# Stream-step kernel on eight cores: two weight blocks taken together behind each norm, with startup, transposes, and cache loads rearranged

## The chip, the cores and the metric

The kernel runs as one program on the eight cores of one Trainium2 chip. No core waits for another, and there is no exchange between them. The metric is device time in microseconds (us) of the slowest core. PE is TensorE, DVE is VectorE, ACT is ScalarE, POOL is GpSimd, SP is SyncE, which issues most DMAs.

## The reference, cut to what matters

A trunk of two layers works on a prompt of 1024 tokens and a second stream of 32 tokens, width 1024, all in float32:

```python
# layer 0 (even): S5 state-space mixer | sliding-window attention, side by side
h = rms_norm(x, norm_mix[0]); proj = h @ w_in_even          # u | q | k | v
x = x + concat([s5_mixer(u), swa_attention(q, k, v)]) @ w_out_even
# layer 1 (odd): gate_b, gate_c, z = split(h @ w_in_odd, 3)
x = x + (gate_b * causal_conv(gate_c * z)) @ w_out_odd
# both layers, after the mixer:
x = x + cross_attention(rms_norm(x, norm_xattn[l]), mem_k[l], mem_v[l], wq, wo)
x = x + conv_ffn(rms_norm(x, norm_ffn[l]), w_up, conv_w, w_down)   # width 2816, width-3 conv on the gate
y = rms_norm(x, norm_final)
```

`mem_k` and `mem_v` come from `mem_prompt @ xattn_wkv` for the prompt and from a cache for the short stream. The outputs are y and all new states, keys and values.

## The kernel before, in words

Each core owns 100 prompt positions and a part of 32 more (138 columns with a halo), and carries them through the whole trunk. Features lie on the partitions, in eight tiles of 128. Weights come as 244 blocks of 128 x 1024 floats (512 KB) through a ring of six slots, `W`. SP issues block n once PE has finished block n-6 (semaphore `w_used`). A float32 matmul is recorded as two records, so a block of eight matmuls shows as 16.

**The front.** The mixer's u projection needs all 1024 positions. It is done in four chunks c of columns (128, 320, 320, 354), with four resident weight tiles `WU` each: `inputs_u(c)`, 16 groups of eight matmuls, written (c, t) below. DVE multiplies each `WU` by the norm's gain before its first use (L381). ACT squares the chunk, POOL adds the eight squared tiles up (`summed(c)`, L1329 and L1332), PE adds over the partitions with one matmul against ones (L965, "the total"), ACT turns it into the reciprocal root RS. DVE then takes the group's result out of PSUM (`spread`, L417). The groups rotate over six PSUM banks, so (2, 2) has to wait for the `spread` of (1, 0), six groups before it.

Each engine runs its own program in order. `schedule()` writes one order of steps, from which PE and ACT take theirs:

squares 0, u 0, rstd 0, squares 1, u 1, squares 2, rstd 1, two memory blocks (`kv`), u 2, squares 3, rstd 2, two `kv`, u 3, rstd 3, project.

So ACT squares chunk 3 once it has copied out the two memory blocks ahead of u 2. DVE's order is written by hand: spread of (0, 0) and (0, 1), a chain of small operations on 128 x 16, spread of (0, 2) and (0, 3), 45 small operations (powers and angles, L460 to L474 and `cmul`, L386 to L391), spread of (1, 0) and (1, 1), 30 operations of `rotations`, spread of (1, 2) and (1, 3), and so on. POOL's is `summed(0)` to `summed(3)` with DMA issues between, and behind `summed(3)` the gain on the weight blocks k, v, q0 to q3 in the ring (L1349, each on 128 x 1024).

**The middle.** `transposes` (L1037) turns 32 tiles through two PSUM banks with ACT copying them out (L1535). Then come the five tiles of window attention (`scores`, `turned`, `values`), filled with `kv` blocks, and the scan on DVE.

**The rest.** There are six norms: x0, f0, c1, x1, f1, fin. In each, DVE adds three PSUM banks to X one after the other (L693) and multiplies by the gain into XG (L699: `xg0`, `xg1`, `xg2`, three, three and two feature tiles); ACT squares, POOL folds the squares (L1402, L1405), and PE makes the total (L1129). Behind the norm, `columns` (L851) multiplies a weight block by XG, feature tile by feature tile. The first block waits for `xg0`, `xg1`, `xg2` as it gets to tiles 0, 3 and 6; the total comes after it. The result is scaled with RSTD, which comes out of the total, as it leaves PSUM. In cross-attention the query blocks alternate over two banks (`query(j)` waits for the exit of j-2, L715). In the FFN the first four results have a bank each. `rows` (L859) and `closing_rows` (L874) are the output projections.

The cached memory keys and values of layer 1 (`KVA[1]`, `KVB[1]`: 4 MB) are loaded from POOL's queue: two of 1 MB before the norm x0, one of 1 MB at the first and one at the fifth `wo` block of layer 0.

## Time and profile before

| | |
|---|---|
| median of 3 runs | 675.16 us (673.65 to 675.6) |
| profiled execution, its own time | 675.92 us |
| its span, slowest core (core 7) | 673.9 us |
| spans of the eight cores | 663.9 to 673.9 us |
| PE busy | 651.0 us, 97% of the span |
| PE weight loads busy | 598.6 us, 89% |
| DVE, ACT, POOL busy | 338.7, 120.0, 106.5 us |
| DMA | 159.28 MB, mean 236 GB/s |

The span runs from the first to the last instruction of a core. The execution's own time is 2.0 us more than the span of its slowest core. PE counts as busy also where it works at half clock, and its ends are modelled, so small gaps show better in the row PEld, the weight loads.

### The profile page before, as it was taken

To read this page: it belongs to the slowest core of one execution; us is meant where nothing else is said; L and a number is where in the kernel's file an instruction comes from. 1 tells how busy PE (TensorE), PEld (TensorE's weight loads), DVE (VectorE), ACT (ScalarE), POOL (GpSimd) and SP (SyncE) were. 2 spreads that over 40 slices of the span, in tenths; PEclk is the share of its full clock that TensorE was granted. 3 is DMA by queue.
4 is the path that set the end of the run, shared out by engine and by line. 5 is a ranking of instruction groups with operands and counts; after the bars stand their busy time and mean duration, and the time that the engine had idled before them with its cause. 6 is when DMAs were issued, how large, how long until landed. Compare 5 with 4: busy or idle time off the path is not lost.

```text
span 673.9 us, 12330 instructions; the slowest of 8 cores (663.9 to 673.9 us)
## 1 busy us (share of the span) xinstructions
PE 651.0 (97%) x5038; PEld 598.6 (89%) x5038; DVE 338.7 (50%) x985; ACT 120.0 (18%) x363; POOL 106.5 (16%) x129
## 2 busy tenths in 40 slices
PE   7799999999999999997999999999999999999997
PEld 7577868777888899987999999999999899999996
DVE  3689977465799702512433333453345143444444
ACT  1412000433310023120211111110011221111112
POOL 1758423104780001001000000000000010000000
PEclk8799999999999999997999999999999999999999
DMA  8971279996447798839888888878897378889882
GB/s 233 305 225 48 83 232 251 148 283 214 135 115 216 252 308 242 272 99 291 263 289 284 283 284 283 281 248 287 281 286 239 104 253 284 291 287 303 282 304 87
DMA packets 49719, 159.28 MB, mean 236 GB/s; under 512 B 6656, under 2 KB 13328, under 8 KB 48528
## 3 DMA queue, kind: packets, MB, share of 16 engines
q1 hardware_dynamic: 40512, 136.26, 63.4%
q0 software_dynamic: 3280, 15.29, 9.1%
q10 hardware_dynamic: 5872, 6.96, 3.6%
q8 instruction: 40, 0.66, 0.4%
q14 instruction: 15, 0.12, 0.1%
HBM read 150.06 MB, written 9.35 MB: 237 GB/s over the span
## 4 chain that ended last, share of the span: by engine, by line
PE 88%; DMA 5%; DVE 2%; ACT 1%; POOL 1%; issue 1%; SPq 0%; ACTq 0%; POOLq 0%; DVEq 0%
PE PS L851 45%; PE PS L859 16%; PE PS L957 8%; PE PS L913 7%; DMA W<-in_w 3%; PE PS L874 2%; DMA WU<-in_w 2%; PE PS L1190 1%; PE PS L898 1%; PE PS L1152 1%; DVE X L693 1%; DVE XG L699 1%; PE PS L1049 1%; PE PS L1016 1%; PE PS L1129 1%
## 5 line engine op out<-in xcount | busy, mean ns | idle before, releaser
L851 PE MATMUL PS<-XG,W 128*128 128x136 f32 (+3 forms) x2048 | 248.0, 278 | 2.4 <-DVE XG L699 2.3
L851 PEld LDWEIGHTS PS<-XG,W 128*128 128x128 f32 x2048 | 241.2, 189 | 4.2 <-DVE XG L699 3.4
L859 PE MATMUL PS<-HID,W 128*128 128x136 f32 (+2 forms) x768 | 95.3, 277 | 0.0
L859 PEld LDWEIGHTS PS<-HID,W 128*128 128x128 f32 x768 | 91.2, 189 | 0.0
L773 DVE TENSOR_TENSOR G<-PS,RSTD 128x106 f32<-128x106 f32 (+1 forms) x44 | 11.7, 267 | 127.9 <-PE PS L851 122.5
L957 PE MATMUL PS<-XC,WU 128*128 128x320 f32 (+2 forms) x256 | 63.1, 408 | 3.1 <-DMA XC<-in_ctx 2.1
L957 PEld LDWEIGHTS PS<-XC,WU 128*128 128x128 f32 x256 | 46.8, 205 | 18.3 <-issue 4.2
L851 PE MATMUL PS<-MR,W 128*128 128x256 f32 x256 | 57.8, 382 | 0.0
L851 PEld LDWEIGHTS PS<-MR,W 128*128 128x128 f32 x256 | 47.9, 190 | 8.2 <-issue 1.2
L913 PE MATMUL PS<-W,MR 128*128 128x256 f32 x224 | 49.6, 381 | 0.0
L913 PEld LDWEIGHTS PS<-W,MR 128*128 128x128 f32 x224 | 42.2, 190 | 8.1 <-issue 2.5
L1631 ACT ACTIVATE STG<-G 128x2 f32<-128x2 f32 x52 | 10.8, 207 | 211.6 <-DVE G L756 211.6
L1402 POOL TENSOR_TENSOR SQ<-SQ 128x414 f32<-128x414 f32 (+2 forms) x5 | 4.5, 903 | 268.6 <-ACT SQ L1582 268.6
L762 DVE SCALAR_TENSOR_TENSOR TAP<-G,COL,TAP 128x138 f32<-128x138 f32 (+2 forms) x104 | 37.5, 360 | 3.7
L693 DVE TENSOR_TENSOR X<-X,PS 128x414 f32<-128x414 f32 (+7 forms) x18 | 9.5, 528 | 45.1 <-PE PS L874 43.2
L859 PE MATMUL PS<-XO,W 128*128 128x138 f32 (+1 forms) x192 | 22.8, 280 | 0.9 <-ACT XO L1624 0.9
L859 PEld LDWEIGHTS PS<-XO,W 128*128 128x128 f32 x192 | 22.4, 190 | 1.4 <-ACT XO L1624 1.4
L1332 POOL TENSOR_TENSOR ACC<-ACC,SQX 128x320 f32<-128x320 f32 (+2 forms) x28 | 22.2, 791 | 4.0 <-POOL ACC L1329 0.2
L1639 ACT ACTIVATE SG<-TAP 128x138 f32<-128x138 f32 (+1 forms) x44 | 14.0, 318 | 34.7 <-DVE TAP L762 34.7
L1582 ACT ACTIVATE SQ<-X 128x414 f32<-128x414 f32 (+7 forms) x18 | 9.1, 507 | 55.3 <-DVE X L697 41.5
L851 PE MATMUL PS<-XC,W 128*128 128x140 f32 (+1 forms) x96 | 17.8, 341 | 0.0
L851 PEld LDWEIGHTS PS<-XC,W 128*128 128x128 f32 x96 | 13.9, 189 | 3.6
(299 smaller groups left out, 709.7 us busy)
## 6 DMA issues: line engine op xcount, KB each, us to landing
W<-in_w SPq DMA_DIRECT2D x244, 512.0 KB, 5.6
KVB<-in_smemkv POOLq DMA_DIRECT2D x4, 1024.0 KB, 10.3
XC<-in_ctx SPq DMA_DIRECT2D x4, 640.0 KB, 15.4
scratch_uj<-UJ ACTq DMA_DIRECT2D x4, 532.0 KB, 12.1
UG<-scratch_uj POOLq DMA_DIRECT2D x8, 266.0 KB, 14.9
out_memkv<-KVS ACTq DMA_DIRECT2D x8, 256.0 KB, 8.4
TMR<-scratch_tm POOLq DMA_DIRECT2D x1, 2048.0 KB, 9.3
WU<-in_w SPq DMA_DIRECT2D x3, 512.0 KB, 10.0
```

Of the source, the lines that this page charges most:

```text
L693: dv.tensor_tensor(x, x, PS[:, b, 0:w * RW].rearrange("p (o t) -> p o t", o=w)[:, :, h:], ALU.add).then_inc(add[prev], 1)
L762: dv.scalar_tensor_tensor(out=TAP[:, e, h:], in0=g[:, j + h:j + ROW], scalar=col(wname, j * width + f), in1=TAP[:, e, h:], op0=ALU.mult, o ...
L773: dv.tensor_tensor(G[:, e, 2 + h:2 + AW], PS[:, 3 + e, h:AW], RSTD[:, h:AW], ALU.mult).then_inc(*v.next(f"ga{f}"))
L851: mm = pe.matmul(out, w[:, k * P:(k + 1) * P], rhs(k), start=k == 0, stop=k == KT - 1)
L859: mm = pe.matmul(acc(o, h), w[:, o * P:(o + 1) * P], x, start=first and o % 3 == 0, stop=closes is not None, skip_group_check=True)
L874: mm = pe.matmul(acc(o, h), w[:, o * P:(o + 1) * P], x, start=False, stop=w is wb, skip_group_check=True)
L913: mm = pe.matmul(PS[:, b, m * NMEM:(m + 1) * NMEM].rearrange("p (u c) -> p u c", u=2), MR[:, k, m * P:(m + 1) * P], both[:, :, k * P:(k + ...
L957: mm = pe.matmul(PS[:, (n + 2) % 6, 0:cols], WU[t][:, k * P:(k + 1) * P], XC[:, k, s0:s0 + cols], start=k == 0, stop=k == KT - 1)
L1332: pool.tensor_tensor(ACC[:, c % 2, 0:cols], ACC[:, c % 2, 0:cols], SQX[:, k % 4, 0:cols], ALU.add).then_inc(xsum, 1)
L1582: act.activation(SQ[:, 3 * b:3 * b + w, h:], X[:, 3 * b:3 * b + w, h:], ACT.Square).then_inc(*na[q].next(f"sq{b}"))
L1631: act.activation(STG[:, i, 0:2, o], G[:, e, AW:AW + 2], ACT.Copy).then_inc(*done.next(f"sa{o}"))
L1639: act.activation(SG[:, f % 2, h:], TAP[:, f % 2, h:], ACT.Silu).then_inc(*fa[l].next(f"silu{f}"))
```

## The change

1. **Two blocks behind each norm.** A new function `opening_columns` takes two weight blocks at once: feature tiles 0 to 2 of both, then 3 to 5 of both (six tiles of each), then the last two of each. It stands behind x0, f0, c1, x1 and f1. The norm's total comes after both.
2. **Startup.** The first chunk's XC loads go from SP's queue to the head of ACT's; GMIX goes the other way. POOL adds up chunk 0 before it issues the loads of C, B and D. The total of chunk 0 is made after group (1, 0), no longer after (0, 3).
3. **Transposes** go through four PSUM banks.
4. **Attention filler.** One `kv` block fewer ahead of `scores(1)`, and two behind `values(0)`.
5. **Cache loads.** KVB[0] comes in eight pieces of 256 KB, one after each of the memory blocks 22 to 29. KVA[1] and KVB[1] come in sixteen pieces of 256 KB, one per step f = 3 to 18 of the first FFN. POOL's folds for x0 and f0 stand ahead of them.

```diff
@@ schedule
-        s += kv(3 if i == 0 else 2 if i < NT else 1) + ([("values", i - 1)] if i else [])
+        s += kv(1 if i in (1, NT) else 2) + ([("values", i - 1)] if i else []) + kv(2 if i == 1 else 0)
@@ tensor
+            def opening_columns(opens, name_a, out_a, rhs_a, name_b, out_b, rhs_b):
+
+                wa, wb = weights(name_a), weights(name_b)
+                for k in (0, 3):
+                    for w, out, rhs in ((wa, out_a, rhs_a), (wb, out_b, rhs_b)):
+                        if w is wa:
+                            pe.wait_ge(*nv[opens].at(f"xg{k // 3}"))
+                        for j in range(k, k + 3):
+                            pe.matmul(out, w[:, j * P:(j + 1) * P], rhs(j), start=j == 0, stop=False)
+                pe.wait_ge(*nv[opens].at("xg2"))
+                for w, out, rhs in ((wa, out_a, rhs_a), (wb, out_b, rhs_b)):
+                    for j in (6, 7):
+                        mm = pe.matmul(out, w[:, j * P:(j + 1) * P], rhs(j), start=False, stop=j == 7)
+                    mm.then_inc(w_used, 1)
...
-                    if t == (3, 2, 1, 1)[c]:
...
+                    if (c, t) == (1, 0):
+                        chunk_total(0)
+                    if c and t == (0, 2, 1, 1)[c]:
+                        chunk_total(c)
...
-                            mm = pe.transpose(PS[:, 4 + n % 2, t * P:(t + 1) * P], (PR, PI)[ri][:, 4 * tq + t].rearrange("p i c -> p (i c)"), IDENT[:])
+                            mm = pe.transpose(PS[:, (4, 5, 2, 3)[n % 4], t * P:(t + 1) * P], (PR, PI)[ri][:, 4 * tq + t].rearrange("p i c -> p (i c)"), IDENT[:])
...
-                query(0)
+                opening_columns(q, ("wq", l, 0), PS[:, 3, h0:RW], xg(h0), ("wq", l, 1), PS[:, 4, h0:RW], xg(h0))
                 total(q, h0)
-                for j in (1, 2, 3):
+                for j in (2, 3):
@@ sync
+            sp.dma_start(GMIX[:], a["cols"][:, 0:KT]).then_inc(gain_ld, 16)
             sp.dma_start(WU[0][:, 0:4 * P], a["w"][0][:, 0:4 * P]).then_inc(wu_ld[0], 16)
-            context_at(0, 0)
             sp.dma_start(WU[0][:, 4 * P:], a["w"][0][:, 4 * P:]).then_inc(wu_ld[4], 16)
-            context_at(0, 1)
@@ gpsimd
-            pool.wait_ge(wu_ld[3], 16)
+            summed(0)
             for t, nm in ((CR, "c_re"), (CI, "c_im"), (BR, "b_re"), (BI, "b_im"), (DD, "d_diag")):
                 pool.dma_start(t[:], a[nm]).then_inc(bc_ld, 16)
-            summed(0)
...
-                pool.dma_start(KB0[:, i, :], a["smemkv"][i]).then_inc(kv_ld[0][i], 16)
+                for p in range(4):
+                    pool.wait_ge(w_used, NTH[KV_UNITS[22 + 4 * i + p]] + 1)
+                    pool.dma_start(KB0[:, i, 512 * p:512 * p + 512], a["smemkv"][i][:, 512 * p:512 * p + 512]).then_inc(kv_ld[0][i], 16)
+
+            folds("x0", 0)
+            folds("f0", 0)
             pool.wait_ge(sv_vec, mark["S"])
...
+            for f in range(16):
+                i, p = f // 8, f % 4
+                cols = slice(512 * p, 512 * p + 512)
+                pool.wait_ge(w_used, NTH["up", 0, f + 3, "gate"] + 1)
+                if f // 4 % 2:
+                    pool.dma_start(KB1[:, i, cols], a["smemkv"][2 + i][:, cols]).then_inc(kv_ld[1][i], 16)
+                else:
+                    pool.dma_start(KVA[1][i][:, cols], a["memkv"][2 + i][:, cols]).then_inc(kv_ld[1][i], 16)
@@ scalar
+            for h in range(2):
+                act.dma_start(XC[:, 4 * h:4 * h + 4, PCH[0]], a["ctx"][:, 4 * h:4 * h + 4, PCH[0]]).then_inc(x_ld[h], 16)
             act.preload_act_table_set("natural_log_exp_and_others")
-            act.dma_start(GMIX[:], a["cols"][:, 0:KT]).then_inc(gain_ld, 16)
```

## Rows read from the trace of the kernel before

**Rows 1.** Two of the cores: span and mean granted TensorE clock.
```profile
core 5: 670.7 us, clock 0.991
core 7: 673.9 us, clock 0.987
```

**Rows 2.** Timeline, PE, front: start, us, operation, [idle before <-releaser].
```profile
8.09 3.65 PE L957 MATMUL PS<-XC,WU 128*128 128x128 f32 x16 [2.12 <-DMA XC<-in_ctx]
12.74 5.65 PE L957 MATMUL PS<-XC,WU 128*128 128x128 f32 x48 [1.00 <-DVE WU L381]
22.52 0.80 PE L965 MATMUL PS<-ACC,ONES 128*128 128x128 f32 x2 [4.13 <-POOL ACC L1332]
...
50.51 8.78 PE L957 MATMUL PS<-XC,WU 128*128 128x320 f32 x32
...
59.66 8.78 PE L957 MATMUL PS<-XC,WU 128*128 128x320 f32 x32
```

**Rows 3.** Timeline, DVE, front: spreads of (0,2),(0,3), then of (1,0),(1,1).
```profile
42.21 0.67 DVE L417 TENSOR_TENSOR UJ<-PS,RS 128x128 f32<-128x128 f32 x2
...
49.52 1.37 DVE L417 TENSOR_TENSOR UJ<-PS,RS 128x320 f32<-128x320 f32 x2
```

**Rows 4.** Timeline, POOL, front: start of summed(3), and the first four gains.
```profile
52.15 0.48 POOL L1329 COPY ACC<-SQX 128x354 f32<-128x354 f32 x1 [9.04 <-ACT SQX L1491]
...
60.52 8.18 POOL L1349 TENSOR_TENSOR W<-W,COL 128x1024 f32<-128x1024 f32 x4
```

**Rows 5.** Windows, core 7: length, busy us (instructions) by engine, PEclk, DMA share, GB/s.
```profile
20.00:30.00 10.00, 7.48 (x18) 5.12 (x19) 5.49 (x13) 4.46 (x12) 6.66 (x11) 0.66 0.97 303
...
43.00:49.00 6.00, 6.00 (x29) 5.12 (x27) 5.42 (x42) 0.39 (x1) 0.10 (x1) 1.00 0.35 78
53.00:60.00 7.00, 7.00 (x28) 4.91 (x27) 6.86 (x13) 2.27 (x6) 6.14 (x7) 1.00 0.26 101
61.00:68.00 7.00, 7.00 (x27) 4.90 (x26) 6.96 (x4) 0.00 (x0) 7.00 (x4) 1.00 0.00 0
```

**Rows 6.** Who waited for whom, PE, core 7: total, times, longest.
```profile
PE PS L1016 <- ACT YB L1530: 0.8, 1, 0.8
PE PS L1037 <- ACT BT L1535: 0.6, 3, 0.3
PE PS L898 <- DMA W<-in_w: 0.6, 1, 0.6
```

**Rows 7.** Timeline, PE, core 7: closing_rows ahead of x0 and of f0.
```profile
262.73 3.93 PE L874 MATMUL PS<-YA,W 128*128 128x138 f32 x32
...
309.26 6.97 PE L874 MATMUL PS<-XO,W 128*128 128x138 f32 x32 [2.95 <-DMA W<-in_w]
```

**Rows 8.** Timeline, PE, core 5: closing_rows ahead of f0.
```profile
308.83 3.42 PE L874 MATMUL PS<-XO,W 128*128 128x138 f32 x27 [2.33 <-DMA W<-in_w]
```

**Rows 9.** Timeline, POOL: the cache load at the first wo block.
```profile
297.20 0.57 POOL L1419 DMA_DIRECT2D KVB<-in_smemkv  x1 [28.35 <-PE PS L859]
```

**Rows 10.** Timeline, PE weight loads, behind norm f0.
```profile
315.94 1.51 PEld L851 LDWEIGHTS PS<-XG,W 128*128 128x128 f32 x12
...
319.79 4.28 PEld L851 LDWEIGHTS PS<-XG,W 128*128 128x128 f32 x36
```

**Rows 11.** Timeline, PE weight loads, and DVE, behind norm x0.
```profile
266.38 1.49 PEld L851 LDWEIGHTS PS<-XG,W 128*128 128x128 f32 x12
...
269.60 5.50 PEld L851 LDWEIGHTS PS<-XG,W 128*128 128x128 f32 x46
...
270.76 0.30 DVE L715 SCALAR_TENSOR_TENSOR XQ<-PS,RSTD 128x138 f32<-128x138 f32 x1 [2.54 <-ACT RSTD L1586]
```

**Rows 12.** Windows, core 7, columns as in rows 5: first FFN; a stretch of full DMA.
```profile
340.00:360.00 20.00, 20.00 (x174) 20.00 (x173) 7.61 (x32) 2.19 (x10) 0.00 (x0) 1.00 0.85 286
236.00:247.00 11.00, 10.53 (x194) 10.07 (x192) 0.00 (x0) 1.16 (x3) 0.00 (x0) 1.00 1.02 310
```

**Rows 13.** DMA issues of the page: KB each, median us to landing.
```profile
W<-in_w SPq DMA_DIRECT2D x244, 512.0 KB, 5.6
```

More of the change, by code:

```diff
@@ L704, in blend @@
                 def blend(i, nm):
-                    dv.wait_ge(kv_ld[l][i], 16 * (1 + l))
+                    dv.wait_ge(kv_ld[l][i], 64 * (1 + l))
                     if l == 0:
@@ L842, in weights, with columns @@
                 return W[:, n % RING, :]
-            def columns(name, out, rhs, opens=None):
+            def columns(name, out, rhs):
                 w = weights(name)
                 for k in range(KT):
-                    if opens and k % 3 == 0:
-                        pe.wait_ge(*nv[opens].at(f"xg{k // 3}"))
                     mm = pe.matmul(out, w[:, k * P:(k + 1) * P], rhs(k), start=k == 0, stop=k == KT - 1)
                 mm.then_inc(w_used, 1)
+            def opening_columns(opens, name_a, out_a, rhs_a, name_b, out_b, rhs_b):
[11 more added lines that the diff above has]
+                    mm.then_inc(w_used, 1)
             def rows(name, x, first, h, closes=None):
@@ L940, in rotate, with chunk_total @@
                 pe.matmul(PS[:, bank, 0:w], ROT[:], QR[:, slot, 0:w], start=True, stop=True).then_inc(*pp.next(x))
+            def chunk_total(c):
+                pe.wait_ge(xsum, KT * (c + 1))
+                if c == 1:
+                    pe.wait_ge(xrs, 1)
+                if c > 1:
+                    pe.wait_ge(kv_copy, 2 * c - 2)
+                n = PCH[c].stop - PCH[c].start
+                pe.matmul(PS[:, 7, 0:n], ONES[:], ACC[:, c % 2, 0:n], start=True, stop=True).then_inc(xtot, 1)
             def inputs_u(c):
@@ L1012, in turned @@
                     pe.wait_ge(*aa.at(f"yb{j - 1}"))
+                else:
+                    pe.wait_ge(par_act, 9)
                 for kv, x in enumerate("ab"):
@@ L1245, in ffn @@
                 for f in range(FT):
-                    if f < FT:
+                    if f == 0:
+                        opening_columns(q, ("up", l, 0, "gate"), PS[:, 3, h:RW], xg(h), ("up", l, 0, "val"), PS[:, 5, h + 2:RW], xg(h + 2))
+                        total(q, h)
+                    else:
                         for c, b, was, h1 in (("gate", 3, "ge", h), ("val", 5, "hv", h + 2)):
@@ L1249, in ffn @@
                                 pe.wait_ge(*v.at(f"{was}{f - 2}"))
-                            columns(("up", l, f, c), PS[:, b + f % 2, h1:RW], xg(h1), q if f == 0 and c == "gate" else None)
-                            if f == 0 and c == "gate":
-                                total(q, h)
+                            columns(("up", l, f, c), PS[:, b + f % 2, h1:RW], xg(h1))
                     if 2 <= f < FT:
@@ L1266, in mixer @@
                                 pe.wait_ge(*v.at(f"{was}{o - lag}"))
-                            columns(("mix", o, c), PS[:, b, h1:RW], xg(h1), "c1" if o == 0 and c == "c" else None)
                             if o == 0 and c == "c":
+                                opening_columns("c1", ("mix", 0, "c"), PS[:, 3, h:RW], xg(h), ("mix", 0, "z"), PS[:, 4, h:RW], xg(h))
                                 total("c1", h)
+                            elif o or c == "b":
+                                columns(("mix", o, c), PS[:, b, h1:RW], xg(h1))
                     if o:
@@ L1412, in _ @@
                 pool.wait_ge(kv_out[j % 3], 16 * (j // 3 + 1))
-            for i in range(2):
-                pool.dma_start(KVA[1][i][:], a["memkv"][2 + i]).then_inc(kv_ld[1][i], 16)
-            folds("x0", 0)
-            for i in range(2):
-                pool.wait_ge(w_used, NTH["wo", 0, 4 * i] + 1)
-                pool.dma_start(KB1[:, i, :], a["smemkv"][2 + i]).then_inc(kv_ld[1][i], 16)
-            folds("f0", 0)
+            for f in range(16):
[4 more added lines that the diff above has]
+                    pool.dma_start(KB1[:, i, cols], a["smemkv"][2 + i][:, cols]).then_inc(kv_ld[1][i], 16)
+                else:
+                    pool.dma_start(KVA[1][i][:, cols], a["memkv"][2 + i][:, cols]).then_inc(kv_ld[1][i], 16)
             folds("c1", 2)
@@ L1534, in transposed @@
                     act.wait_ge(par_pe, n + 1)
-                    act.activation(BT[:, 4 * (n % 4):4 * (n % 4) + 4, n // 4, :], PS[:, 4 + n % 2, :].rearrange("p (t c) -> p t c", t=4), ACT.Copy).then_inc(par_act, 1)
+                    act.activation(BT[:, 4 * (n % 4):4 * (n % 4) + 4, n // 4, :], PS[:, (4, 5, 2, 3)[n % 4], :].rearrange("p (t c) -> p t c", t=4), ACT.Copy).then_inc(par_act, 1)
             def block_inputs(t):
```

16 lines of the change are left out of this document (5 added, 11 removed).

## The prediction, before the run

> **What bounds the kernel now.** First the spans of all cores: they lie between 663.9 and 673.9 us, the slowest is core 7, core 5 is 3.2 us shorter [rows 1]. So the time is that of core 7, and what core 7 alone loses can be won only down to core 5. Then the busy shares: PE is busy 97% of the span, so only gaps and slow stretches of PE are to be had, or work taken away, and the change takes none away. So I read PE's timeline for gaps, and for each the engine that ended it. Four places matter: the front, where PE waits 2.12 us for XC, 1.00 us for the gain and 4.13 us for POOL's sum of chunk 0 [rows 2]; small waits in the middle [rows 6]; the closing rows ahead of f0, where PE waits 2.95 us for a weight block and then runs its 32 records in 6.97 us, which took 3.93 us ahead of x0 [rows 7]; and the norms [rows 10, 11]. Behind f0 PE has no gap but at the norms. Last I read DVE and POOL in the front, as both are nearly full there in places [rows 5].
>
> **The change part by part.**
>
> *Startup, on PE.* Chunk 0 comes from a queue of its own and so a little earlier; I expect (0, 0) to follow the warm-up matmuls at 8.09 - 2.12 = 6.0 us, where it waited until 8.09. The next groups wait for the gain on WU, which ended at 12.74 [rows 2] and hangs on the same bytes ahead as before. So PE now stands idle from about 8 to 12.7, and around the wait of 4.13 us the granted clock fell to a mean of 0.66 [rows 5]. (0, 0) took 3.65 us for 16 records at half clock, and the 48 records behind it 5.65 us at full [rows 2]: the bounds for them are 0 and 5.65 us more. I take 1.5. Group (0, 3), which ended at 12.74 + 5.65 = 18.4, ends at 19.9.
>
> From 18.4 to 50.51, where the two memory blocks end and (2, 0) starts, lie 32.1 us [rows 2]. 4.13 are the wait that the change removes, since (1, 0) needs no sum. Some 3.0 are the half clock behind it, priced by the same event ahead of f0: 6.97 - 3.93 [rows 7]. So 25.0 us of work are left; with 0.3 for the total of chunk 1, which now meets the sum of chunk 1, the memory blocks end at 19.9 + 25.3 = 45.2, 5.3 us earlier than before.
>
> *Startup, on POOL and DVE: where the gain is lost.* ACT squares chunk 3 behind the copies of these memory blocks, so POOL's summed(3) follows them: it started 1.64 us after their end, at 52.15, and its four gains ended at 60.52 + 8.18 = 68.7, 18.2 us after [rows 2, 4]. Now it starts at 46.8 and the gains run from 55.2 to 63.4. But DVE isn't earlier: its chain starts with RS of chunk 0, and that total moves from 22.52 [rows 2] to 19.9 + 4.3 = 24.2, behind (1, 0). So the spread of (0, 2), (0, 3) moves from 42.21 to 43.8, and ends at 44.5 [rows 3]. 45 operations follow before the spread of (1, 0), which frees the bank of (2, 2). Before, they fell in a stretch in which POOL did nothing: 42 operations in 6 us, 7 a us. While POOL adds up, DVE gets 13 through in 7 us, and during the gains 4 in 7 us, as many as POOL does [rows 5]. So: 16 operations until 46.8, 16 more in the 8.4 us of summed(3), 5 in the 8.2 us of the gains, the last 8 in 1.1 us; then the spread of (1, 0), half of 1.37 us [rows 3]. (2, 2) starts at 65.2, and not at 59.66 [rows 2]: 5.5 us later. PE arrives at 45.2 + 9.2 = 54.4 and stands for 10.8 us, so it comes back at half clock: 3.0 us again. The front costs +8.5. Bounds: -5.3 if DVE is in time, +11.5 if all 48 early records run at half clock and delay both chains. The other spreads and the blocks behind follow PE and have room, as POOL is then idle.
>
> The Trainium skill (SBUF — State Buffer, section Who interferes with whom) has VectorE and GpSimd share one pair of SBUF ports, held for a whole instruction by whichever started first. By that, DVE's operations on two SBUF tensors pass only between two of POOL's, and the sum comes out the same; had the two engines shared the port by bandwidth, the 29 operations would be through in about 9 us and PE would stand about 2 us.
>
> *SP, ACT and POOL queues.* SP issues two loads of 256 KB fewer and one of 4 KB more; ACT issues the two ahead of COL and IDENT. COL is wanted by DVE only behind the gains on WU: nothing. The loads of C, B, D go out behind POOL's first sum, and DVE wants them behind the spread of (1, 3): nothing, and their landing time if that cover were gone.
>
> *Middle.* Four banks let PE run ahead of ACT's copies: -0.6, bounds 0 and -0.9. The pair of memory blocks now behind values(0) covers the copy that PE waited 0.8 us for. The 2 MB of cache loads that ran beside the wait of 0.6 us at L898 are gone [rows 6]. Together -2.0. The order of memory blocks alone costs nothing, since their number is the same and PE finds all of them loaded. The new wait of turned(0) for all eight copies lies behind two memory blocks: nothing.
>
> *Ahead of f0.* A cache load of 1 MB was issued at 297.2 [rows 9], just when PE began to free ring slots, and the seventh or eighth wo block came late: 2.95 us of wait and 3.04 us of half clock, 6.0 in all on core 7 [rows 7]. Core 5 waits 2.33 us and keeps its clock [rows 8], so the slowest core could fall from 673.9 to 668.4 by this alone [rows 1]: bounds -5.5 and -6.0. I take -6.0, as the front is set anew on all cores. POOL's new waits on w_used have folds c1 queued behind them, far ahead of their need.
>
> *First FFN.* The 4 MB now come beside the weights. PE takes 16 records a block, 174 in 20 us [rows 12], so a step of three blocks is 5.52 us, and 1.57 MB + 0.26 MB in it are 332 GB/s; it was 286 at a share of 0.85 [rows 12]. The nearest row with full engines, and with loads of both queues, is 310 GB/s [rows 12]: 5.92 us a step, 0.40 late, 6.4 us in 16 steps. Against that stands slack: a block is issued five blocks ahead of its need, 9.2 us, and lands after 5.6 [rows 13], so 3.6 us. That gives 2.8; the low end is 0, the high end 10.8 at 286 GB/s. I take 1.0.
>
> *The openings.* f0: the first block's loads began at 315.94, and the second block started at 319.79 [rows 10] and took 16 x 0.118 = 1.9, to 321.7. Now 32 records run through, 3.8 us, as xg1 and xg2 come while there is work; with the total's 0.7 that ends at 320.4: -1.2. c1 and f1 have the same pattern; three times -1.2. At x0 the third query block waits for the exit of the first, which waits for RSTD, which waits for the total. The total started at 268.9 (0.7 before 269.60) and the exit 1.86 us later, at 270.76 [rows 11]. Now the total starts at 266.38 + 3.8 = 270.2, and the exit ends at 270.2 + 1.86 + 0.3 = 272.3. Query 2 would have started at 269.60 + 1.9 = 271.5: +0.8, and x1 the same. In the FFN and the mixer more banks, or the third block, cover this. Together -2.0; bounds -5 if the exit is in time, and 0.
>
> **Sum** for core 7: 8.5 - 2.0 - 6.0 + 1.0 - 2.0 = -0.5. Its execution took 675.92 us, 0.76 above the median. 675.16 - 0.5 is 674.7.
>
> **The rivals.**
> *A, DVE is in time.* The 29 operations pass at more than about 4 a us beside POOL, or POOL starts later than I have it, and PE keeps its 5.3 us with no half clock. -5.3 - 2.0 - 6.0 + 1.0 - 2.0 = -14.3: 661. For it: DVE had that rate when POOL stood still. Against it: 13 and 4 operations in 7 us [rows 5].
> *B, slower: the first FFN starves.* If the engines carry less than 319 GB/s for 16 steps (29.4 MB in 88.3 + 3.6 us), PE waits; at 286 GB/s 10.8 us, which gives 684.5, at 300 GB/s 6, which gives 680. For it: 310 GB/s was a share of 1.02, so full [rows 12]. Against it: 286 at 0.85 is 336 at 1.
> *C, the stall costs less.* PE stays warm at the start and comes back warm: -1.5 - 3.0, which gives 670. For it: the clock also held through the wait of 1.00 us [rows 2]. Against it: a wait of 2.95 us was enough to lose it [rows 7].
>
> **How the numbers follow.** A measurement of this kernel can't tell less than 0.3%, 2 us, from no change. Forecast as summed: 0.51, with its own range 671 to 678; A 0.22, C 0.15, B 0.12. Of the forecast's 0.51 a fifth falls on either side beyond 2 us. Faster: 0.22 + 0.15 + 0.10 = 0.47; slower 0.12 + 0.10 = 0.22; within 0.3%: 0.31. The range for 8 in 10 takes in A at 661 and B up to 680: 660 to 680.
>
> **What would show it.** Right: PE idle for 8 to 12 us ahead of (2, 2), ended by DVE's L417, with 4 to 6 DVE operations during the first four gains; a granted clock of 0.5 behind it; no wait for W at L874; a wait of about 1.5 us ahead of the third query block at x0 and x1; a second block behind f0 that ends 4.5 us after the first began; FFN steps near 5.5 us with the DMA share near 1. Wrong: PE starts (2, 2) ahead of 59.66 us (A), or PE waits for W in the first FFN (B). The prediction falls above all if DVE's 45 operations come before POOL's sum.

## The result, and the profile after

The changed kernel took 682.97 and 683.57 us in its undisturbed executions beside 673.65 to 675.60 for the kernel before on the same chip: the ratio is 1.013, with a 95% interval of 1.010 to 1.015. So it is 1.3% slower, some 8.5 us, where the forecast was 674.7, within 0.3% of no change. (In many executions, here and below, a die of four cores ran at a lower granted clock; times, ratios and stretches rest on the others.) The cores of the profiled execution, with core 1 now the slowest and core 7, which was the slowest before, the fastest:

```profile
core 1: 681.7 us, clock 0.986
...
core 7: 666.5 us, clock 0.991
```

To see where the time went I cut each core's PE timeline at the last matmul of group (3, 3), which ends the front, and then at the start of each norm's total. In us, mean of the eight cores and the range, and on the right the slowest core of before (7) against the slowest of after (1):

| stretch | before, mean | after, mean | core 7 before | core 1 after | difference |
|---|---|---|---|---|---|
| front, to the end of (3, 3) | 89.9 (87.8 to 91.6) | 95.7 (94.1 to 98.4) | 91.6 | 94.7 | +3.1 |
| middle, to the total of x0 | 177.6 | 176.7 (175.8 to 179.2) | 177.3 | 179.2 | +1.8 |
| x0 to f0 | 46.3 (44.2 to 50.2) | 44.2 | 50.2 | 44.2 | -6.0 |
| f0 to c1, the first FFN | 125.2 (all cores) | 131.1 (125.7 to 136.9) | 125.2 | 136.9 | +11.8 |
| c1 to x1 | 61.1 | 60.0 | 61.1 | 60.0 | -1.1 |
| x1 to f1 | 43.3 | 43.3 | 43.3 | 43.3 | 0 |
| f1 to the end | 125.3 | 123.4 | 125.3 | 123.4 | -1.9 |

The right column adds up to the 7.8 us between 673.9 and 681.7. PE's waits on core 1 (engine, line, releaser: us in total, times, longest) show the two places at once: W, which nothing waited for in the FFNs before, and UJ. Of the waits for W, 7.3 us lie in the first FFN (4.3 at L871 and all 3.0 at L848) and 2.9 us ahead of x0, in the middle.

```profile
PE PS L871 <- DMA W<-in_w: 7.2, 7, 2.0
PE PS L978 <- DVE UJ L417: 5.5, 1, 5.5
PE PS L978 <- DVE WU L381: 3.5, 2, 2.7
PE PS L848 <- DMA W<-in_w: 3.0, 3, 2.4
PE PS L848 <- DVE XQ L715: 2.5, 2, 1.2
```

**The front.** PE's timeline on core 1, to be read beside [rows 2]:

```profile
6.80 1.07 PE L978 MATMUL PS<-XC,WU 128*128 128x128 f32 x8
10.60 2.05 PE L978 MATMUL PS<-XC,WU 128*128 128x128 f32 x8 [2.72 <-DVE WU L381]
13.38 11.66 PE L978 MATMUL PS<-XC,WU 128*128 128x128 f32 x64 [0.74 <-DVE WU L381]
24.89 0.38 PE L961 MATMUL PS<-ACC,ONES 128*128 128x128 f32 x2
...
45.83 8.78 PE L978 MATMUL PS<-XC,WU 128*128 128x320 f32 x32
54.45 0.70 PE L961 MATMUL PS<-ACC,ONES 128*128 128x320 f32 x2
60.63 10.94 PE L978 MATMUL PS<-XC,WU 128*128 128x320 f32 x32 [5.49 <-DVE UJ L417]
```

The memory blocks end at 45.83 and the total of chunk 0 comes at 24.89, where it came at 22.52 [rows 2]. Then (2, 2) waits 5.49 us for the spread of (1, 0), and comes back at half clock: 10.94 us where it took 8.78. All eight cores have this wait, at 5.5 us each. POOL's timeline, and two windows of all engines (length, busy us and instructions of PE, PEld, DVE, ACT, POOL, then PEclk, DMA share, GB/s), answer to [rows 4, 5]:

```profile
47.46 0.53 POOL L1351 COPY ACC<-SQX 128x354 f32<-128x354 f32 x1 [2.44 <-ACT SQX L1517]
48.14 7.48 POOL L1354 TENSOR_TENSOR ACC<-ACC,SQX 128x354 f32<-128x354 f32 x7
55.58 7.59 POOL L1370 TENSOR_TENSOR W<-W,COL 128x1024 f32<-128x1024 f32 x4
```

```profile
47.50:55.50 8.00, 7.64 (x29) 5.04 (x27) 7.69 (x21) 3.26 (x8) 6.99 (x8) 1.00 0.41 118
55.60:63.10 7.50, 2.47 (x5) 1.69 (x6) 7.27 (x13) 0.58 (x2) 7.50 (x5) 0.66 0.00 0
```

And DVE in these windows: of operations of one size (128x16), some take 0.16 us and some 0.8 to 1.0 beside POOL's sums and 1.8 beside its gains. POOL's seven sums of 1.07 us each, counted from 48.14, end at 51.35, 52.42 and 53.49, among others, and DVE's slow operations at 51.33, 52.42 and 53.50.

```profile
44.13 0.67 DVE L417 TENSOR_TENSOR UJ<-PS,RS 128x128 f32<-128x128 f32 x2
...
50.49 0.84 DVE L386 TENSOR_TENSOR AS<-AS 128x16 f32<-128x16 f32 x1
51.26 0.16 DVE L387 TENSOR_TENSOR AS<-AS 128x16 f32<-128x16 f32 x1
51.34 0.16 DVE L388 TENSOR_TENSOR AS<-AS 128x16 f32<-128x16 f32 x1
51.43 0.16 DVE L389 TENSOR_TENSOR AS<-AS 128x16 f32<-128x16 f32 x1
51.62 0.80 DVE L390 TENSOR_TENSOR AS<-AS 128x16 f32<-128x16 f32 x1
...
55.66 1.87 DVE L388 TENSOR_TENSOR AS<-AS 128x16 f32<-128x16 f32 x1
57.46 0.17 DVE L389 TENSOR_TENSOR AS<-AS 128x16 f32<-128x16 f32 x1
...
59.85 1.37 DVE L417 TENSOR_TENSOR UJ<-PS,RS 128x320 f32<-128x320 f32 x2
```

**The first FFN.** The totals of f0 and c1 on core 1 are 136.9 us apart:

```profile
318.12 0.87 PE L1149 MATMUL PS<-SQ,ONES 128*128 128x138 f32 x6
...
455.04 0.86 PE L1149 MATMUL PS<-SQ,ONES 128*128 128x136 f32 x6
```

The DMA view of 100 us of it (325 to 425) gives for each queue the packets, MB, and share of the 16 engines' time; q1 is SP's, with the weights, and q0 is POOL's, with the cache. First core 1 after, then core 7 before:

```profile
DMA packets 7900, 28.43 MB, mean 284 GB/s; under 512 B 975, under 2 KB 975, under 8 KB 7894
...
q1 hardware_dynamic: 6772, 24.67, 78.7%
q0 software_dynamic: 1122, 3.68, 19.0%
...
W<-in_w SPq DMA_DIRECT2D x46, 512.0 KB, 9.8
```

```profile
q1 hardware_dynamic: 7666, 27.90, 83.8%
...
W<-in_w SPq DMA_DIRECT2D x54, 512.0 KB, 5.3
```

The engines are full (98%), yet carry 284 GB/s, hardly more than the 280 of before. A weight block takes 9.8 us to land where it took 5.3, and it is issued 9.2 us ahead of its need, so PE waits. The cache took 19.0% of the engines' 1,600 engine-us for 3.68 MB, 83 engine-us a MB; the weights took 51.

### The profile page after: what moved, and what is told of

It reads as the page before. It is cut to its first block, busy times and chain, and to the rows that moved or that the text cites. A ratio compares the mean times of both kernels' runs of the same rounds, so it can differ in the third digit from the quotient of the medians.

```text
span 681.7 us, 12351 instructions; the slowest of 8 cores (666.5 to 681.7 us)
## 1 busy us (share of the span) xinstructions
PE 650.8 (95%) x5038; PEld 598.8 (88%) x5038; DVE 334.4 (49%) x985; ACT 118.7 (17%) x363; POOL 117.6 (17%) x147
## 4 chain that ended last, share of the span: by engine, by line
PE 80%; DMA 12%; DVE 6%; ACT 1%; issue 1%; ACTq 0%; SPq 0%; DVEq 0%
PE PS L848 38%; PE PS L871 15%; DMA W<-in_w 10%; PE PS L925 6%; PE PS L978 6%; PE PS L886 3%; PE PS L859 2%; DMA WU<-in_w 1%; PE PS L1210 1%; PE PS L910 1%; PE PS L1172 1%; PE PS L1069 1%; PE PS L863 1%; PE PS L1024 1%; PE PS L1036 1%
## 5 line engine op out<-in xcount | busy, mean ns | idle before, releaser
L848 PE MATMUL PS<-XG,W 128*128 128x134 f32 (+3 forms) x1888 | 229.6, 279 | 6.7 <-DMA W<-in_w 3.0
L848 PEld LDWEIGHTS PS<-XG,W 128*128 128x128 f32 x1888 | 223.6, 190 | 8.4 <-DVE XQ L715 2.9
L871 PE MATMUL PS<-HID,W 128*128 128x136 f32 (+2 forms) x768 | 95.8, 277 | 4.3 <-DMA W<-in_w 4.3
L871 PEld LDWEIGHTS PS<-HID,W 128*128 128x128 f32 x768 | 91.1, 189 | 5.2 <-DVE HID L785 2.5
L848 PE MATMUL PS<-MR,W 128*128 128x256 f32 x256 | 58.1, 382 | 0.0
L848 PEld LDWEIGHTS PS<-MR,W 128*128 128x128 f32 x256 | 47.8, 190 | 8.7 <-issue 1.8
L1657 ACT ACTIVATE STG<-G 128x2 f32<-128x2 f32 x52 | 10.7, 206 | 219.4 <-DVE G L756 219.4
L871 PE MATMUL PS<-XO,W 128*128 128x138 f32 (+1 forms) x192 | 22.8, 280 | 0.9 <-ACT XO L1650 0.9
L871 PEld LDWEIGHTS PS<-XO,W 128*128 128x128 f32 x192 | 22.4, 190 | 1.4 <-ACT XO L1650 1.4
L848 PE MATMUL PS<-XC,W 128*128 128x140 f32 (+1 forms) x96 | 17.8, 341 | 0.0
L777 DVE TENSOR_TENSOR VR<-PS,RSTD 128x136 f32<-128x136 f32 (+1 forms) x44 | 13.1, 298 | 9.5 <-PE PS L848 6.5
```

The lines of the kernel that those rows point to most:

```text
L777: dv.tensor_tensor(VR[:, e, h2:], PS[:, 5 + e, h2:RW], RSTD[:, h2:], ALU.mult).then_inc(*v.next(f"hv{f}"))
L848: mm = pe.matmul(out, w[:, k * P:(k + 1) * P], rhs(k), start=k == 0, stop=k == KT - 1)
L871: mm = pe.matmul(acc(o, h), w[:, o * P:(o + 1) * P], x, start=first and o % 3 == 0, stop=closes is not None, skip_group_check=True)
L1657: act.activation(STG[:, i, 0:2, o], G[:, e, AW:AW + 2], ACT.Copy).then_inc(*done.next(f"sa{o}"))
```

## The experiments

Two theories for the 8.5 us, with the rivals in each run; the expectations quote them by number. Theory 1: the 16 cache loads starve the weights of the first FFN, by their bytes (1a) or by their short rows (1b). Theory 2: DVE's chain, started late, falls beside POOL's sums and gains, and PE waits for it ahead of (2, 2).

There were eighteen runs. The column "change" is the slowest core of each die of four that counts, averaged over the executions, less the same of the kernel before on the same chip (670.0 to 671.4 us); it can be had for every run, and moves with the time. The whole change has 679.5, near +9 by this measure. The other columns are stretches of one profiled execution, mean of the cores that count; where nothing is said the rest is as in the kernel that was edited. The four runs that load the same 2 MB in the same four pieces in the first FFN (the split version twice, and the last two rows) have 124.0, 124.7, 125.4 and 124.7 there, so a difference under 1.5 us between two rows of that column says little.

| run | change, us | front | x0 to f0 | first FFN |
|---|---|---|---|---|
| openings only | -2.1 | 89.4 | 46.3 | 123.7 |
| startup only | -3.5 | 86.0 | 46.0 | 125.2 |
| total of chunk 0 late, only | +6.1 | 95.7 | 45.5 | 125.2 |
| change, sum of chunk 3 late | +0.5 | 88.5 | 44.3 | 133.1 |
| change, total of chunk 0 back | +0.6 | 86.8 | 44.2 | 134.0 |
| the same, on another chip | -2.1 | 86.2 | 44.2 | 130.0 |
| change, loads back | +5.1 | 94.6 | 45.3 | 123.8 |
| change, loads in x0, 2 KB rows | +3.9 | 95.2 | 51.0 | 123.7 |
| change, 4 KB rows | +2.4 | 95.5 | 44.2 | 127.5 |
| total back, 4 KB rows | -5.7 | 86.3 | 44.2 | 125.1 |
| total back, 8 KB rows | -8.8 | 86.1 | 44.2 | 125.8 |
| total back, same 16 pieces in 4 KB rows | -6.9 | 86.1 | 44.2 | 127.0 |
| total back, loads in x0, 8 KB rows | -7.7 | 86.4 | 46.3 | 123.7 |
| total back, loads split | -10.5 | 86.2 | 44.2 | 124.0 |
| the same, on another chip | -10.7 | 86.7 | 44.3 | 124.7 |
| split, 2 KB rows in the FFN | -10.4 | 85.9 | 44.2 | 124.4 |
| split, x0's carried cache in whole loads | -10.3 | 86.3 | 44.2 | 125.4 |
| split, no paired opening at x0 and x1 | -12.4 | 86.7 | 44.7 | 124.7 |

### The front: which step costs

**Total of chunk 0 back.** The changed kernel, and in `inputs_u`:

```diff
-                    if (c, t) == (1, 0):
-                        chunk_total(0)
-                    if c and t == (0, 2, 1, 1)[c]:
+                    if t == (3, 2, 1, 1)[c]:
```

> The changed kernel with the total of chunk 0 back behind group (0, 3); the rest of the start as in the change. POOL's sum of chunk 0 ended at 10.77 us, far ahead of 19.2 where (0, 3) ends, so PE should not wait for it. Theory 2: DVE's chain starts 5.7 us earlier, its 45 operations are over before POOL starts on chunk 3 at 47.5, group (2, 2) waits for nothing (5.5 us) and keeps its clock (2.2 us): front 7.7 us shorter, time 676. Rival: DVE's chain isn't bound by that total (WU, ACT's squares of chunk 1 ahead of RS), and the wait stays at 3 us or more: time 680 or above.

Measured: 674.8 us, ratio 1.0014 (1.0000 to 1.0028) where the change has 1.013; the front fell from 95.7 to 86.8. PE's timeline on its core 1:

```profile
18.57 0.39 PE L961 MATMUL PS<-ACC,ONES 128*128 128x128 f32 x2
...
54.37 0.70 PE L961 MATMUL PS<-ACC,ONES 128*128 128x320 f32 x2
54.90 8.78 PE L978 MATMUL PS<-XC,WU 128*128 128x320 f32 x32
```

The total starts at 18.57 without a wait, and (2, 2) at 54.90 without a wait and at full clock: 8.9 us off the front, of which 5.5 are the wait and 2.2 the clock behind it. DVE's spread of (1, 0) comes at 44.58 here, ahead of POOL's sum of chunk 3.

**Sum of chunk 3 late.** The changed kernel; POOL waits ahead of `summed(3)` for DVE's spread of (1, 0):

```diff
+            pool.wait_ge(*pv.at("u0b"))
             summed(3)
```

> The changed kernel where POOL starts the sum of chunk 3 only behind DVE's spread of (1, 0). Theory 2 (DVE is held up by POOL): the 45 operations run at 7 a us, the spread comes at about 51, PE finds the bank free at 54.6, front 7.7 us shorter, time 676; the sum of chunk 3 ends at about 60 and the gains at 68, ahead of need. Rival (DVE's own chain is too long): the spread stays behind 55, PE still waits 2 us or more.

Measured: 672.4 to 677.1 us, ratio 1.002 (0.999 to 1.005), front 88.5. POOL, then PE, of core 2:

```profile
51.99 0.48 POOL L1351 COPY ACC<-SQX 128x354 f32<-128x354 f32 x1 [7.21 <-DVE UJ L417]
```

```profile
54.71 8.78 PE L978 MATMUL PS<-XC,WU 128*128 128x320 f32 x32
```

Here the total is as late as in the change; only POOL is out of DVE's way, and the wait ahead of (2, 2) is gone. The spread came at the 51 us that was expected. So POOL's sums and gains are what holds DVE's chain up, and the late total is what puts the chain beside them.

**Startup only, and the late total only.** Both on the kernel before; the first with the edits of `sync`, `gpsimd` and `scalar` at the start, the second with the place of the total:

```diff
-                    if t == (3, 2, 1, 1)[c]:
+                    if (c, t) == (1, 0):
+                        chunk_total(0)
+                    if c and t == (0, 2, 1, 1)[c]:
```

> The kernel before with chunk 0 of XC on ACT's queue, the gain column on SP's and POOL's first sum ahead of the small loads; totals where they were. In the run with the total of chunk 0 put back the front ended at 84.6 to 87.9 us, against 87.8 to 91.6 before. Theory: the wait of up to 4.1 us for the sum of chunk 0 goes and the clock stays up behind it: front 3 to 4 us shorter, time 0.5% less, 671.5. Rival: the same bytes ahead of WU leave PE idle for the gain instead, front unchanged.

> The kernel before with the total of chunk 0 alone moved behind (1, 0). The sum of chunk 0 is ready at about 22 us in this kernel, so the total comes when it came and DVE loses nothing; PE does 2.2 us of (1, 0) in the wait. POOL starts on chunk 3 some 2 to 4 us earlier, with 38 of DVE's 45 operations through. Theory 2: group (2, 2) waits for nothing or under 1 us and the front is 2 to 4 us shorter, 672. Rival (the place of the total is itself the harm): PE waits for 5 us ahead of (2, 2) and the front is 3 us longer, 678.

Measured: the startup alone takes 3.9 us off the front, as expected. The late total alone puts 5.8 us on it, and this is my miss: the rival came true. PE's timeline on core 7:

```profile
24.17 0.38 PE L949 MATMUL PS<-ACC,ONES 128*128 128x128 f32 x2
...
59.94 10.96 PE L966 MATMUL PS<-XC,WU 128*128 128x320 f32 x32 [5.49 <-DVE UJ L417]
```

```profile
46.77 0.53 POOL L1335 COPY ACC<-SQX 128x354 f32<-128x354 f32 x1 [2.43 <-ACT SQX L1497]
```

```profile
43.45 0.67 DVE L417 TENSOR_TENSOR UJ<-PS,RS 128x128 f32<-128x128 f32 x2
```

The wait is the 5.49 us of the whole change. I had the total at 22 us, but the granted clock was 0.50 from 10 to 16 us, under the first of the 64 records ahead of it, so it came 1.65 us later than with the wait [rows 2]. DVE's spread of (0, 2) moved with it by only 1.2 us, from 42.21 to 43.45 [rows 3]. The larger part is POOL's: it starts on chunk 3 at 46.77 and not at 52.15 [rows 4], 5.4 us earlier, because PE no longer stands for the sum of chunk 0. My expectation took 2 to 4 us for that. Even with DVE's old times, where the spread of (1, 0) came at 49.52 [rows 3], the end of its chain would have met POOL. The two parts don't add up either: with the late total the startup gains nothing, as the front is 95.7 us with it (the whole change) and without it.

### The first FFN: which loads cost, and why

**Loads back.** The changed kernel with the 4 MB for x1 where the kernel before loads them; POOL's pieces for x0's carried cache stay.

```diff
+            for i in range(2):
+                pool.dma_start(KVA[1][i][:], a["memkv"][2 + i]).then_inc(kv_ld[1][i], 16)
             folds("x0", 0)
+            for i in range(2):
+                pool.wait_ge(w_used, NTH["wo", 0, 4 * i] + 1)
+                pool.dma_start(KB1[:, i, :], a["smemkv"][2 + i]).then_inc(kv_ld[1][i], 16)
             folds("f0", 0)
```

> The changed kernel with the 4 MB of cache for x1 loaded where the kernel before loads it (two loads of 1 MB ahead of x0, two at the first and fifth wo block). Theory 1, the first FFN starves: the stretch from the total of f0 to that of c1 falls from 125.7 to 136.9 us (by core) back to 125.2 on every core, and the stretch from x0's total to f0's rises from 44.2 to 46 to 50 on some cores. The slowest core then comes out near 673, the time near 673 to 675 us, 1.3% below the change as a whole. Theory 2, the loss lies in the front (the wait ahead of group (2, 2)) and the long first FFN is something else: the time stays at 683.

Measured: 679.8 us, ratio 1.009 (1.006 to 1.011). The first FFN is 123.7 to 124.0 on all cores, so the loads were its whole loss. But the time fell by only 4 us, as the middle went from 176.7 to 181.4. The first two loads now stand behind the paced pieces in POOL's queue, and go out at 239.6 on core 1, just behind the last of them; on core 7 of the kernel before they went out at 232.0 and no pieces ran beside them. PE then waits for W ahead of x0 (4.1 us in all on core 1). That the pieces and the loads together are the cause I read from this; no run separates it. Theory 1 holds for the stretch; my sum for the time missed this.

**Loads in x0, short rows.** The 16 pieces moved: two behind each of the query blocks 4 and 6, twelve behind the last scores.

> The changed kernel with the same 16 pieces of 256 KB issued inside x0: four beside the query blocks 4 and 6, twelve behind the last scores, where the DMA share was 0.02 to 0.00 for 8 us. Theory 1 (starvation by sheer bytes): 3 MB at about 300 GB/s fit in the 10 us of idle engines, so both the first FFN (125.2 us on all cores) and the stretch from x0 to f0 (44.2) are at their best; slowest core 671, time about 673 us. Rival: whatever is loaded there delays the wo blocks 6 and 7 as in the kernel before, x0 to f0 goes to 47 to 50 us, time 676 to 678.

Measured: 676.1 to 678.3 us, ratio 1.006 (1.003 to 1.008); x0 to f0 51.0 on the mean, so the rival. Window, DMA queue of 296 to 304, and PE's timeline, core 1:

```profile
298.00:302.00 4.00, 3.53 (x35) 3.12 (x28) 0.48 (x1) 0.62 (x2) 3.77 (x8) 1.00 0.98 166
```

```profile
q0 software_dynamic: 373, 1.26, 81.9%
```

```profile
315.31 7.00 PE L886 MATMUL PS<-XO,W 128*128 128x138 f32 x32 [3.76 <-DMA W<-in_w]
```

With hardly a weight block in flight, the engines of core 1 were full at 166 GB/s: 83 engine-us a MB once more. So the pieces can be slow by themselves, not only beside weights, and they have rows of 2 KB. But the same kind of piece, also alone, ran fast on core 3 of this run:

```profile
294.00:298.00 4.00, 3.52 (x30) 3.31 (x29) 0.00 (x0) 0.62 (x2) 2.46 (x5) 1.00 0.97 373
```

That is 41 engine-us a MB. So 83 is no fixed price of 2 KB rows. Something else, for instance what the other cores ask of the memory at that moment, must make the difference; no run tests it.

**Longer rows.** Loads of 4 MB in the same stretch of the FFN, in 8 pieces of 512 KB (the diff) or 4 loads of 1 MB, and in x0 as loads of 1 MB; all on the base with the total back, the first also on the change itself.

```diff
-            for f in range(16):
-                i, p = f // 8, f % 4
-                cols = slice(512 * p, 512 * p + 512)
-                pool.wait_ge(w_used, NTH["up", 0, f + 3, "gate"] + 1)
-                if f // 4 % 2:
+            for f in range(8):
+                i, p = f // 4, f % 2
+                cols = slice(1024 * p, 1024 * p + 1024)
+                pool.wait_ge(w_used, NTH["up", 0, 2 * f + 3, "gate"] + 1)
+                if f // 2 % 2:
```

> The changed kernel with the total of chunk 0 behind (0, 3) (the base of this and the next two), and the same 4 MB in the same stretch of the first FFN, in 8 pieces of 512 KB with rows of 4 KB in place of 16 pieces with rows of 2 KB. In the trace of the change the pieces took 19% of the engines' time for 3.68 MB, the weights 78.7% for 24.67 MB: 1.6 times as much a byte. Theory 1a (bytes alone exceed what the engines carry): no difference, first FFN 127 to 139 us, time 675. Theory 1b (the short rows): the pieces cost 7% less of the engines' time, the first FFN falls to 124 to 126 us on all cores, time 666 to 668.

> As the last, with 4 loads of 1 MB, rows of 8 KB, every fourth step of the first FFN. Theory 1a: 127 to 139 us. Theory 1b: the same bytes an engine-second as the weights, but each load of 1 MB stands for 3.4 us in the way of the weights, against 3.6 us of slack: 124 to 127 us, time 666 to 669.

> The same base, the 4 MB loaded within x0 in loads of 1 MB (rows of 8 KB): one behind query block 5, three behind the last scores. The run with pieces of 2 KB rows carried 166 GB/s at a share of 0.98 when only they were in flight, and PE then waited 3.8 us for the weight block of L886 and lost its clock. Theory 1b: at 310 GB/s the 3 MB are through by 305 us, no wait for weights, x0 to f0 44.2, first FFN 123.7, slowest core near 662, time 664. Theory 1a: 49 to 52 us as with the short rows, time 671.

> The change as it is, with the 16 pieces of 256 KB (rows of 2 KB) replaced by 8 of 512 KB (rows of 4 KB) in the same steps of the first FFN. Theory 1b (short rows take more of the engines' time per byte): the first FFN falls from 125.7 to 136.9 us to 123.7 to 128, everything else stays, time 683.5 - 8.5 = 675. Theory 1a (the bytes): 683.

Measured: the first FFN is 125.1 and 125.8, and 127.5 on the change itself; that one is 2.4 us slower than before in place of 9. For the time there is one execution each: 667.3 with the 4 KB rows, 664.5 with the loads in x0. In x0 it is neither 44.2 on all cores nor 49 to 52: three of six cores lose 3.6 to 4.6 us.

**The same pieces, 4 KB rows.** The runs so far changed number and size with the rows, on another chip than their base. This one keeps 16 pieces of 256 KB and their times, each of 64 partitions by 4 KB, beside its base:

```diff
-                cols = slice(512 * p, 512 * p + 512)
+                cols, rows_ = slice(1024 * (p % 2), 1024 * (p % 2) + 1024), slice(64 * (p // 2), 64 * (p // 2) + 64)
```

> The change with the total of chunk 0 behind (0, 3); the first FFN loads the same 16 pieces of 256 KB at the same steps, each of 64 partitions by 4 KB in place of 128 partitions by 2 KB. Theory 1b (the rows): first FFN 123.7 to 128 us, mean near 125.6 as with 8 pieces of 512 KB; time 668. Rival (number of loads, or a queue that takes turns a load at a time): 128 to 139 as in the control, time 675.

> The base of e14, e16 and e17, rows of 2 KB, on the same chip: as before, first FFN 127 to 139 us, mean 134, slowest core 672. If it were near 126 here, the chip made the difference and not the rows.

Measured: 665.8 us (ratio 0.989, 0.988 to 0.991) and 671.0 (0.997, 0.995 to 0.999). The first FFN is 127.0 against 130.0. The queues of core 6 in 315 to 415, base first:

```profile
q1 hardware_dynamic: 6726, 24.48, 77.1%
q0 software_dynamic: 1193, 3.93, 20.8%
```

```profile
q1 hardware_dynamic: 7527, 27.40, 84.2%
q0 software_dynamic: 1280, 4.20, 16.7%
```

85 engine-us a MB against 64 for the cache. Core 6 is the dearest of the base; over all cores the base has 71 (59 to 85) against 63 (61 to 66). The stretch without such loads is 123.7, so the excess is 6.3 us with 2 KB rows and 3.3 with 4 KB: the shorter rows, twice as many of them for the same bytes, are about half, and the rest stays. The base itself came out 4 us lower here than on its first chip (130.0 for 134.0), so part of what the 4 KB rows showed above was the chip.

**Loads split.** On the base with the total back: 2 MB in whole loads behind the last scores of x0, and 2 MB in the FFN in four pieces, one every fifth step; then the same 2 MB in eight pieces with 2 KB rows.

```diff
+            pool.wait_ge(*cp[0].at("S3"))
+            pool.dma_start(KVA[1][0][:], a["memkv"][2]).then_inc(kv_ld[1][0], 16)
+            pool.dma_start(KB1[:, 0, :], a["smemkv"][2]).then_inc(kv_ld[1][0], 16)
             folds("f0", 0)
-            for f in range(16):
+            for f in range(4):
+                pool.wait_ge(w_used, NTH["up", 0, 5 * f + 3, "gate"] + 1)
```

> The change with the total of chunk 0 behind (0, 3), and the 4 MB split: two loads of 1 MB behind the last scores of x0, where the engines stood idle, and four of 512 KB in the first FFN, one every fifth step. The 2 MB in x0 need 6.8 us at 310 GB/s and are through by 302; in the FFN the engines have to carry 303 GB/s in place of 332. Theory 1b: x0 to f0 44.2 and first FFN 123.7 to 125 on all cores, slowest core 659, time 661: faster than both kernels by 2%. Rival (any load beside the wo or up blocks costs): 44.2 to 48 in the one or 126 in the other, time 665.

> As the run with the loads split between x0 and the first FFN (which carried 2 MB in rows of 4 KB there, 123.8 to 124.8 us), with these 2 MB in 8 pieces with rows of 2 KB. At 80 us of engine time a MB against 50, on 16 engines, 2.1 MB cost 10.5 us against 6.6; weights and cache then need 118.6 of the 123.7 us on the average core. Theory 1b by such sums: 124 to 127 us, mean 125. Rival (the bytes alone): 123.8 to 124.8, no difference.

> The version with the split loads once more, as the comparison for e18 on this chip and as a repeat of the result of 0.984 on another: 661 to 663 us, stretches as before.

Measured: 661.7 to 663.6 us, ratio 0.984 (0.980 to 0.987), first FFN 124.0; the repeat 661.4. With 2 KB rows 662.8, ratio 0.985 (0.983 to 0.987), first FFN 124.4, beside 124.7 for the repeat. So at half the bytes no cost of the rows can be seen on the mean (one core has 126.6): here the rival fits, though 124.4 lies in both ranges. What decides seems to be the sum, bytes a step against what the engines carry, with the rows counting only when that is at the edge.

**Carried cache of x0 in whole loads**, on the split version, to see who delays the blocks ahead of x0:

```diff
-                for p in range(4):
-                    pool.wait_ge(w_used, NTH[KV_UNITS[22 + 4 * i + p]] + 1)
-                    pool.dma_start(KB0[:, i, 512 * p:512 * p + 512], a["smemkv"][i][:, 512 * p:512 * p + 512]).then_inc(kv_ld[0][i], 16)
+                pool.dma_start(KB0[:, i, :], a["smemkv"][i]).then_inc(kv_ld[0][i], 16)
```

> The run with the split loads, with the carried half of the cache for x0 in two loads of 1 MB where the kernel before has them, in place of 8 pieces of 256 KB paced by the memory blocks. In the change some cores wait 2 to 3 us for weights ahead of x0 (front to x0 179.2 for 175.75). Theory: whole loads land far ahead and the stretch is 175.75 on all cores, time as with the split or 1 us less. Rival: the old waits of 0.6 to 1.7 us for weights in the middle come back, 176.3 to 177.4 on all.

Measured: ratio 0.985 (0.983 to 0.987), no difference. The middle is 175.8 on seven cores and 176.8 on one; with the pieces single cores had 177.3 to 181.2. That speaks for the theory, but two or three late cores in a profile don't prove it.

### The openings

> The kernel before with the paired openings alone. By the prediction each of f0, c1 and f1 gives 1.2 us and x0 and x1 lose 0.8 each: 2 us faster in all (0.3%). By the trace of the whole change, c1 to x1 fell by 1.1 us and f1 to the end by 1.9, x1 to f1 by nothing: 3 to 4 us faster (0.5%). The first FFN's stretch should fall from 125.16 to about 123.7 us.

Measured: the first FFN 123.7 on all cores, c1 to x1 60.0, f1 to the end 123.4, as expected; 2.1 us faster, the 2 of the prediction and less than the 3 to 4 of this expectation. For x0 and x1 the split version with the old opening there:

```diff
-                opening_columns(q, ("wq", l, 0), PS[:, 3, h0:RW], xg(h0), ("wq", l, 1), PS[:, 4, h0:RW], xg(h0))
+                query(0)
                 total(q, h0)
-                for j in (2, 3):
+                for j in (1, 2, 3):
```

> The version with the split loads, with the paired opening undone at x0 and x1 and kept at f0, c1 and f1. By the prediction's terms each of the two costs 0.8 us, so this is 1.6 us faster (0.24%) than e19: front to x0 plus x0 to f0, and c1 to x1 plus x1 to f1, each 0.8 us shorter. Rival: what the third query block waits for (1.2 us in the trace of the change) is less than what the second block's matmuls fill, and it is 1 to 2 us slower.

Measured: 660.1 to 662.6 us, ratio 0.981 (0.980 to 0.983), the fastest kernel of the study. The total and the blocks behind it on core 2, with the paired opening and then without:

```profile
264.02 0.87 PE L1147 MATMUL PS<-SQ,ONES 128*128 128x138 f32 x6
266.12 4.04 PE L848 MATMUL PS<-XG,W 128*128 128x138 f32 x32 [1.23 <-DVE XQ L715]
```

```profile
263.15 0.97 PE L1150 MATMUL PS<-SQ,ONES 128*128 128x138 f32 x6
263.96 5.82 PE L851 MATMUL PS<-XG,W 128*128 128x138 f32 x48
```

Without it three query blocks follow the total and PE waits for nothing. The best cores go from 175.75 to 174.39 us up to x0's total and from 44.24 to 44.73 behind it: 0.87 us at x0; the same sum for x1 gives 0.89 - 0.45 = 0.44.

## Why the prediction was wrong, step by step

**The step that failed: the first FFN, +1.0 us.** It is the term that was mis-sized. Core 1 has +11.8, and as the opening saves 1.4 in the same stretch the loads cost 13.2 there and 7.3 on the mean core. The prediction took 310 GB/s from a stretch whose cache loads had rows of 8 KB, and gave 6.4 us late less 3.6 of slack, 2.8; then it took 1.0. The change has rows of 2 KB. With longer rows the excess measured 1.4 to 3.8 us, near those 2.8; with the short rows 6.3 to 10.3 on the mean of the cores. The one comparison on one chip gives the rows 3.0 of 6.3 us; what makes the rest is open. The argument against rival B, that 286 GB/s at a share of 0.85 is 336 at 1, failed as well: at a share of 0.98 core 1 carried 284. Secondly the time is that of the slowest of eight, and the excess was 2 to 13 us by core: the prediction summed for core 7, which here lost least in this stretch and as a whole became 7.4 us faster, 673.9 to 666.5. That core 7 is the slowest was true of the one profiled execution only: over 41 executions of the kernel before, each of the eight cores was the slowest at least once. So rival B came true, with 0.12: its mechanism and its mark (PE waits for W) are in the trace. That its 684.5 is 1 us off is in part luck: it has 8.5 us for the front and 10.8 for the loads, where the slowest cores have 3.1 and 13.2, and the middle and the openings miss in opposite ways too.

That a load costs more in small DMAs is also in the Trainium skill (DMA: Bandwidth & Descriptors, section Rules for kernel authors: 128 partitions and at least 1 MiB a DMA for most bandwidth). The traces agree in direction: on core 1 of the change 83 engine-us a MB for 256 KB pieces, 51 for the weight blocks of 512 KB. They also show 41 for such pieces alone, so size isn't all of it. But at that same size 64 partitions by 4 KB did better than 128 by 2 KB, 63 against 71, so here the measurement decides for the rows and against the count of partitions.

**The front, +8.5.** The chain of steps is the one forecast: memory blocks end at 45.83 (45.2), POOL starts at 47.46 (46.8), gains end at 63.17 (63.4), PE idles for L417 and comes back at half clock. The step that missed is DVE's rate beside POOL: 21 operations in 8.0 us of sums in place of 16, and the last six ahead of the spread in 4.2 us of gains, in place of 5 in 8.2. So the spread came at 59.85 and not at 64.5, and the wait is 5.49 and not 10.8 (5.47 on core 7), the clock's part 2.2 and not 3.0. The prediction scaled a rate over unlike operations: the 4 in 7 us [rows 5] are of 128x256, 2.1 us each beside a gain, while most of the 29 are of 128x16, and the two memsets took 0.07 us each beside a gain. A DVE operation that meets POOL waits until POOL's ends (0.84 us for 0.16), and then those that don't depend on it run through at once; the operations of this stretch are mostly of that kind. Front measured: +2.5 on core 7, +5.8 on the mean, both in the forecast's direction. The blocking is as the Trainium skill has it (SBUF — State Buffer, section Who interferes with whom), and the trace agrees.

**Middle, -2.0.** Right on the mean: -0.8, in which x0's total starts 1.0 to 1.4 us later because of the opening. Core 7 has -1.6.

**Ahead of f0, -6.0.** Right: 50.2 to 44.2 on core 7, and 44.2 on every core.

**The openings, -2.0.** The stretches behind x0's total of the run without the paired opening at x0 and x1 are together 4.3 us shorter than before, so f0, c1 and f1 gave 1.4 each where 1.2 was forecast; x0 and x1 cost 0.87 and 0.44 where 0.8 was. That is -3.0 by the stretches; the run with the openings alone has -2.1 in its times.

Slowest core against slowest core the terms were +3.1 for the front, +1.8 for the middle (late weight blocks of core 1 and the later total of x0 in it), -6.0 ahead of f0, +13.2 for the loads in the first FFN and -4.4 for the openings behind x0's total (-1.4, -1.1, -1.9): +7.7. The range of 660 to 680 ended short of it, because the high end took rival B at 300 GB/s and not at the 286 that the prediction itself had worked out at 684.5.

## What to carry to other kernels

Moving loads away from a place where they delay one block gains only if the place they go to has room: compare bytes a step with what the engines carried at a share near 1, in loads of the same size and row length if there are any, allow for a wide spread, and do it for the slowest core, not the mean. Where it is at the edge, put whole loads where the engines stand idle and halve the rest; here that turned +0.1% (with the total of chunk 0 back) into -1.6%, and -1.9% with the old opening where the next block waits for the total. Taking away a wait on one engine also brings forward what hangs on that engine. Where another engine's chain doesn't move with it, the two can come to lie side by side and contend for a resource: with the total of chunk 0 late, POOL's sum came 5.4 us earlier, DVE's chain 1.2 us later, and the front cost 5.8 us.
